# RWKV stage: projections in the order keys, r, values, with two pairs of heads prepared beside them

### What does this kernel compute?

```python
# h: normalised input, hs: h shifted by one token; mix(c) = h + (hs - h) * mu[c]
r = mix(R) @ w_rkv[0];  k = mix(K) @ w_rkv[1];  v = mix(V) @ w_rkv[2]      # 512x1024 @ 1024x1024
w = w0 + tanh(mix(W) @ w1) @ w2          # decay, low rank 64
a = sigmoid(a0 + (mix(A) @ a1) @ a2)     # low rank 64
g = sigmoid(mix(G) @ g1) @ g2            # gate, low rank 160
kk = unit_norm_per_head(k * k_k);  k = k * (1 + (a - 1) * k_a)
# 16 heads of 64: state S = S*exp(-exp(-0.5)*sigmoid(w)) - (S kk)(kk a)^T + v k^T;  y = S r
y = group_norm(y) + sum(r * k * r_k) * v;  x = x + (y * g) @ w_o
```

### Which lines change?

The order of the projections becomes k, r, v. The low-rank products of decay and a go beside the second half of the keys, the key norms beside the keys too, and the gate's beside r. Pair 0 is prepared and its triangle made beside r; GpSimd inverts its diagonal blocks beside v; pair 1 is prepared beside v. The core begins at `invert(0)`, with no rounds ahead. The bonus term (r, k, r_k) becomes steps of its own, and `rest(0)`, the last step for pair 1 and the preparation of pair 2 stand beside `invert(0)`. The small weights w2 and a2 are loaded in two parts, the first before the projections. `rest(j)` also turns v.

```diff
-    for name, c in (("v", 2), ("r", 0), ("k", 1)):
+    for name, c in (("k", 1), ("r", 0), ("v", 2)):
...
+def strips_by_tile(k, stage, i, outs, xh, xl, x_signal, x_event, k0, nk, kt_all, after_strip):
+    pe, s, wh, wl = k.pe, k.s, k.Wh[i % 2], k.Wl[i % 2]
+    for kt in range(k0, k0 + nk):
+        pe.wait_ge(*x_signal.at(x_event(kt)))
+        for o in range(4):
+            w = slice((kt - k0) * 512 + o * P, (kt - k0) * 512 + o * P + P)
+            mm = mm3(pe, outs[o][:, :], wh[:, w], wl[:, w], xh[:, kt, :], xl[:, kt, :], kt == 0, kt == kt_all - 1)
...
 def rwkv_tensor(k):
...
+    def beside_k(n):
+        if n >= 8:
+            next(low)
+        if n >= 9:
+            add_norm(n - 9)
+
+    linear_tensor(k, "rwkv_k", "k", KT, 2, k.Hh, k.Hl, s.h_lo, lambda kt: (K_, kt), lambda o: (s.r_kept, ("k", o)), beside_k,
+                  by_tile=True)
+    head, first = head_tensor(k, 0), first_tensor(k, 0)
+
+    def beside_r(n):
+        if n == 0:
+            add_norm(KT - 1)
+            k.bank.give("knorm")
+        if n == 1:
+            run(head, 1)
+        if 4 <= n < 12:
+            next(low_g)
+        if n == 8:
+            run(head, 8)
+        if n == 11:
+            run(first, 1)
+
+    linear_tensor(k, "rwkv_r", "r", KT, 2, k.Hh, k.Hl, s.h_lo, lambda kt: (R_, kt), lambda o: (s.r_kept, ("r", o)), beside_r)
+    bonus, head, first = bonus_tensor(k, 0), head_tensor(k, 1), first_tensor(k, 1)
+
+    def beside_v(n):
+        if n == 5:
+            run(bonus, 2)
+            run(head, 1)
+        if n == 9:
+            run(head, 8)
+        if n == 13:
+            run(first, 1)
...
 def rwkv_vector(k):
...
+    run(head, 2)
+    shift_vector(k, (G_, 6))
+    run(head, 2)
+    shift_vector(k, (G_, 7))
+    run(first, 2)
     mix_vector(k, V_, range(KT))
...
+    bonus, head, first = bonus_vector(k, 0), head_vector(k, 1), first_vector(k, 1)
+    run(bonus, 1)
+    run(head, 4)
+    run(bonus, 2)
+    run(head, 8)
+    run(first, 2)
...
 def rwkv_scalar(k, mlp_stage):
...
+    act.dma_start(k.W2[0][0:HD, :], k.io["rwkv_w2"][0][:, 0:2 * P]).then_inc(*s.lora_loaded.tick())
+    act.dma_start(k.W2[0][HD:P, :], k.io["rwkv_a2"][0][:, 0:2 * P]).then_inc(*s.lora_loaded.tick("lora"))
...
+            cut_hi(k, min(k.turn("act", "v") + 1, last))
+            if (g, k0) == (0, 0):
+                run(head, 4)
+            if (g, k0) == (0, 4):
+                run(head, 1)
...
 def rwkv_gpsimd(k):
...
     linear_gpsimd(k, "r", KT, 2)
     last = k.place["pool"] + 3
-    for _ in range(4):
-        cut_lo(k, min(k.turn("pool", "k") + 1, last))
+    for n in range(4):
+        cut_lo(k, min(k.turn("pool", "v") + 1, last))
+        if n == 0:
+            pool.wait_ge(*s.mixed.at((V_, KT - 1)))
+            pool.memset(k.LT[1], 0.0).then_inc(*s.cleared.tick(("lt", 1)))
+            invert_blocks(k, 0)
...
-    for j in range(-2, KT + 1):
-        parts = []
-        if j >= 0:
-            parts.append((invert(j), INVERT) if j < KT else (gates(), GATES))
+    last_bonus = prepare[2](k, 1)
+    for j in range(KT + 1):
+        parts = [(invert(j), INVERT) if j < KT else (gates(), GATES)]
         if j >= 1:
             parts.append((states(j - 1), STATES))
         if j < KT:
...
+            steps = [(rest(j), REST)] + ([(last_bonus, BONUS)] if j == 0 else [])
+            if j + 2 < KT:
+                steps += [(f(k, j + 2), n) for f, n in zip(prepare, (HEAD, FIRST, BONUS))]
+            parts.append((chain(*(f for f, _ in steps)), sum(n for _, n in steps)))
+        weave(*parts)
...
 def core_gpsimd(k):
...
+    pool.wait_ge(*s.knorm.at(KT - 1))
+    put_odd_rows(0)
+    pool.wait_ge(*s.linear.at(("rwkv_v", 1, NB - 1)))
+    clear(0)
+    for j in range(1, KT):
+        invert_blocks(k, j)
+        if j == 1:
+            clear(1)
+        put_odd_rows(j)
```

More of the change, by code:

```diff
@@ L543, in linear_tensor @@
             i, wh, wl = take_weights(k, name)
+            if by_tile and cg == 0:
+                strips_by_tile(k, stage, i, outs, xh, xl, x_signal, x_event, k0, nk, kt_all, after_strip)
+                strips += 4
+                n_pieces += 1
+                if after_piece:
+                    after_piece(n_pieces - 1)
+                continue
             for o in range(4):
@@ L1576, in low_wa_tensor @@
     pe.wait_ge(*s.low_loaded.at("all"))
-    for c, at in ((W_, 0), (A_, HD)):
-        out = take(k, ("low", c), s.low_act, c, keep=True)
-        for j in range(KT):
+    outs = {c: take(k, ("low", c), s.low_act, c, keep=True) for c in (W_, A_)}
+    for j in range(KT):
+        for c, at in ((W_, 0), (A_, HD)):
             pe.wait_ge(*s.mixed.at((c, j)))
-            pe.matmul(out[at:at + HD, :], k.WA[:, j, at:at + HD], mixed(k, (c, j))[:, :], start=(j == 0),
+            pe.matmul(outs[c][at:at + HD, :], k.WA[:, j, at:at + HD], mixed(k, (c, j))[:, :], start=(j == 0),
                       stop=(j == KT - 1)).then_inc(*s.low.tick((c, j)))
-            if j == KT - 1:
+        if j == KT - 1:
+            for c in (W_, A_):
                 k.bank.give(("low", c))
-            yield
+        yield
 def low_g_tensor(k):
@@ L1632, in mix_scalar, with run @@
         if c == R_:
[L1633 to L1634 removed]
+            k.act.wait_ge(*k.s.linear.at(x_used("rwkv_k", 2, j)))
+        if c == V_:
             k.act.wait_ge(*k.s.linear.at(x_used("rwkv_r", 2, j)))
         k.act.activation(k.Hh[:, j, :], mixed(k, (c, j))[:, :], ACT.Copy).then_inc(*k.s.h_hi.tick((c, j)))
+def run(steps, n):
+    for _ in range(n):
+        next(steps, None)
 def rwkv_tensor(k):
@@ L1647, in rwkv_tensor @@
             i, wh, wl = take_weights(k, "v")
-            for kt in range(k0, k0 + 4):
-                if g == 0:
+            tiles = [(t, kt) for t in range(NB) for kt in range(k0, k0 + 4)] if k0 else [
+                (t, kt) for kt in range(k0, k0 + 4) for t in range(NB)]
+            for n, (t, kt) in enumerate(tiles):
+                if g == 0 and n < 4 and k0 or g == 0 and not k0 and t == 0:
                     pe.wait_ge(*s.h_lo.at((V_, kt)))
[L1651 to L1667, removed]
-    knorm = take(k, "knorm", s.prep, "rn", keep=True)
-    pe.wait_ge(*s.rwkv_loaded.at("rwkv"))
[L1671 to L1674, removed]
@@ L1695, in rwkv_vector @@
                                  in1=k.bank["rwkv", "rstd"][:, :], op0=ALU.mult, op1=ALU.mult).then_inc(*s.rw_h.tick(j))
-    mix_vector(k, V_, range(KT))
[L1697 to L1716, removed]
+    mix_vector(k, K_, range(KT))
+    dve.tensor_scalar(k.omka[:, :], k.vecs[:, ka0:ka0 + KT], -0.5, 1.0, ALU.mult, ALU.add).then_inc(*s.prep.tick("omka"))
+    for n, name in enumerate(("rwkv_w0", "rwkv_a0", "rwkv_k_a")):
+        at = VAT[name]
+        dve.tensor_scalar(k.half[:, n * KT:n * KT + KT], k.vecs[:, at:at + KT], 0.5, None,
+                          ALU.mult).then_inc(*s.prep.tick(("half", n)))
+    for mix in LOW_WA[:12]:
+        shift_vector(k, mix)
+    mix_vector(k, R_, range(4))
+    for mix in LOW_WA[12:]:
+        shift_vector(k, mix)
+    mix_vector(k, R_, range(4, KT))
+    dve.wait_ge(*s.lora_loaded.at("lora"))
+    dve.wait_ge(*s.knorm.at(KT - 1))
+    dve.tensor_scalar(k.RN[:, :], k.bank["knorm"][0:16, :], 1e-24, None, ALU.max).then_inc(*s.prep.tick("rn"))
+    shift_vector(k, (G_, 0))
+    shift_vector(k, (G_, 1))
+    dve.wait_ge(*s.rw_root.at("rn"))
+    dve.reciprocal(k.RN[:, :], k.RN[:, :]).then_inc(*s.prep.tick("rn_root"))
+    head, first = head_vector(k, 0), first_vector(k, 0)
+    run(head, 2)
+    shift_vector(k, (G_, 2))
+    run(head, 2)
+    shift_vector(k, (G_, 3))
+    run(head, 2)
+    shift_vector(k, (G_, 4))
+    run(head, 2)
+    shift_vector(k, (G_, 5))
+    run(head, 2)
+    shift_vector(k, (G_, 6))
+    run(head, 2)
+    shift_vector(k, (G_, 7))
+    run(first, 2)
+    mix_vector(k, V_, range(KT))
+    bonus, head, first = bonus_vector(k, 0), head_vector(k, 1), first_vector(k, 1)
[4 more added lines that the diff above has]
+    run(first, 2)
 def rwkv_scalar(k, mlp_stage):
@@ L1727, in rwkv_scalar @@
[L1727 to L1740, removed]
@@ new lines, in begin_r, with beside_r @@
+    def begin_r(n):
+        if n == 2:
+            mix_scalar(k, R_, range(4))
+    linear_scalar(k, "k", KT, 2, keep_k, begin_r)
+    for c, rows, fn in ((W_, slice(0, HD), ACT.Tanh), (A_, slice(HD, P), ACT.Copy)):
+        act.wait_ge(*s.low.at((c, KT - 1)))
+        act.activation(k.TWA[rows, :], k.bank["low", c][rows, :], fn).then_inc(*s.low_act.tick(c))
+    mix_scalar(k, R_, range(4, KT))
+    head = head_scalar(k, 0)
+    def beside_r(n):
+        if n == 0:
+            act.wait_ge(*s.prep.at("rn"))
+            act.activation(k.RN[:, :], k.RN[:, :], ACT.Sqrt).then_inc(*s.rw_root.tick("rn"))
+            run(head, 4)
+        if n == 1:
+            run(head, 1)
@@ L1766, in rwkv_scalar @@
[L1766 to L1774, removed]
+    head = head_scalar(k, 1)
     for g in range(2):
         for k0 in range(0, KT, 4):
```

(183 more changed lines are left out.)

352 lines of the change are left out of this document (158 added, 194 removed).

### Where does the old version spend its time?

How to read it: one execution, slowest core, us unless ns; L and a number is a source line. 1 busy time by engine, 2 the same in 40 slices (tenths; PEclk the granted TensorE clock), 3 DMA queues, 4 the chain that set the end, 5 groups by cost and what they waited for, 6 DMA issues and landing times.

```text
span 2689.1 us, 29853 instructions
## 1 busy us (share of the span) xinstructions
PE 2466.3 (92%) x12002; PEld 1922.9 (72%) x12002; DVE 1018.6 (38%) x1664; ACT 841.9 (31%) x1239; POOL 1064.8 (40%) x592
## 2 busy tenths in 40 slices
PE   7989999998997689989999989999969986999997
PEld 5666788886565466657888868888857765788885
DVE  3674420224742576354203232202254554321224
ACT  3344431332232233333313332312232352322221
POOL 5577444443232443124444433444334313344431
PEclk9999999998998699989999999999979978899998
DMA  4210223224121222122322222333222202133320
GB/s 148 63 32 23 88 95 104 100 94 151 47 65 59 46 46 48 34 94 81 105 97 94 94 80 83 104 94 94 65 77 96 84 1 78 52 105 95 94 94 32
DMA packets 166913, 210.79 MB, mean 78 GB/s; under 512 B 30517, under 2 KB 97546, under 8 KB 166442
## 3 DMA queue, kind: packets, MB, share of 16 engines
q1 hardware_dynamic: 165520, 205.91, 24.3%
q10 hardware_dynamic: 1258, 2.98, 0.4%
HBM read 199.69 MB, written 9.97 MB: 78 GB/s over the span
## 4 chain that ended last, share of the span: by engine, by line
PE 80%; DVE 10%; ACT 4%; issue 3%; POOL 2%; DMA 1%; SPq 0%; ACTq 0%; DVEq 0%; POOLq 0%
PE bank L520 23%; PE bank L522 22%; PE bank L521 22%; DVE h_lo L617 1%; PE bank L1912 1%; DVE score L914 1%; POOL prob L1036 1%; PE bank L1966 1%; DVE top L911 1%; DVE ssq L649 1%; ACT scratch L634 1%; DVE scratch L1506 1%; PE bank L2656 1%; PE bank L690 1%; DVE diag L681 1%
## 5 line engine op out<-in xcount | busy, mean ns | idle before, releaser
L503 POOL TENSOR_TENSOR w_lo<-raw,w_hi 128x2048 fp32r<-128x2048 f32 (+2 forms) x174 | 789.6, 4539 | 1270.9 <-ACT w_hi L472 1270.9
L520 PE MATMUL bank<-h_hi,w_lo 128*128 128x512 f32 x1832 | 736.2, 402 | 53.7 <-DVE h_lo L617 34.6
L522 PE MATMUL bank<-h_hi,w_hi 128*128 128x512 f32 x1832 | 722.5, 394 | 0.0
L521 PE MATMUL bank<-h_lo,w_hi 128*128 128x512 f32 x1832 | 722.3, 394 | 0.0
L472 ACT ACTIVATE w_hi<-raw 128x2048 fp32r<-128x2048 f32 (+2 forms) x174 | 327.1, 1881 | 793.0 <-PE bank L522 793.0
L520 PEld LDWEIGHTS bank<-h_hi,w_lo 128*128 128x128 f32 x1832 | 349.4, 191 | 162.3 <-issue 40.6
L521 PEld LDWEIGHTS bank<-h_lo,w_hi 128*128 128x128 f32 x1832 | 350.0, 191 | 74.6 <-issue 3.8
L522 PEld LDWEIGHTS bank<-h_hi,w_hi 128*128 128x128 f32 x1832 | 349.3, 191 | 74.3
L520 PE MATMUL bank<-u_hi,w_lo 128*128 128x512 f32 x512 | 199.2, 389 | 0.0
L522 PE MATMUL bank<-u_hi,w_hi 128*128 128x512 f32 x512 | 199.2, 389 | 0.0
L521 PE MATMUL bank<-u_lo,w_hi 128*128 128x512 f32 x512 | 199.2, 389 | 0.0
(11 more groups left out here) (391 smaller groups left out, 2998.4 us busy)
## 6 DMA issues: line engine op xcount, KB each, us to landing
raw<-in_w_ffn_in SPq DMA_DIRECT2D x88, 512.0 KB, 4.7
raw<-in_mlp_w_up SPq DMA_DIRECT2D x32, 1024.0 KB, 5.5
raw<-in_mlp_w_down SPq DMA_DIRECT2D x32, 1024.0 KB, 5.0
raw<-in_w_ffn_out SPq DMA_DIRECT2D x20, 1024.0 KB, 5.0
raw<-in_rwkv_w_rkv SPq DMA_DIRECT2D x12, 1024.0 KB, 5.0
raw<-in_w_mix_in SPq DMA_DIRECT2D x12, 1024.0 KB, 5.1
raw<-in_dsa_w_in SPq DMA_DIRECT2D x8, 1024.0 KB, 5.3
raw<-in_dsa_w_o SPq DMA_DIRECT2D x8, 512.0 KB, 6.2
```

What stands on the lines that cost most here:

```text
L503: pool.tensor_tensor(k.Wl[w][:, 0:n], raw[:, 0:n], k.Wh[w][:, 0:n], ALU.subtract).then_inc(*s.w_lo.tick(i))
L520: pe.matmul(out, wl, xh, start=first, stop=False)
L521: pe.matmul(out, wh, xl, start=False, stop=False)
L522: return pe.matmul(out, wh, xh, start=False, stop=last)
```

### How fast was the old version?

| | us |
|---|---|
| three runs, median | 2692.11 |
| lowest and highest | 2687.97, 2695.17 |
| profiled execution, its own time | 2690.41 |
| its span in the profile | 2689.1 |

### Did it help?

New time over old: 1.0046, so close to no change.

| | before | after |
|---|---|---|
| median of five runs, us | 2692.11 | 2703.90 |
| lowest and highest, us | 2687.01, 2696.16 | 2701.73, 2710.46 |
| ratio, 95% interval | | 1.0046 [1.0026, 1.0065] |
| profiled execution, its own time, us | 2690.41 | 2710.46 |
| its span, us | 2689.1 | 2709.1 |

The kernel became slower by about half a per cent. The profiled execution after is the slowest of its five, so the profile shows 20.0 us where the medians differ by 11.8.

The account below looks back on a forecast made before the run. It took TensorE to bound the projections and latency the kernel behind them. Terms -53 + 8 + 5 + 2 = -38 gave about 2654 us, 2652 with round 0 a little shorter; range 2638 to 2670.

Parts of the forecast that it names:

- The serial chain: Between last projection matmul and pair 0's first inversion level: preparation, triangle, GpSimd's block inversion; moved beside r and v, removes nearly 53 us.
- VectorE was idle beside r and v: In the projections: VectorE does nothing in the stretch before their end, so the chain can run there.
- What comes back to the projections: Work and stalls landing on TensorE in the projections: 8 us, plus 5, plus 2.
- 8 us of matmuls: On TensorE: for each of two pairs about four passes of triangle-product size, 1.06 us each, some 8 us.
- 5 us of waiting for GpSimd's cuts: In v: GpSimd's 15.5 us inversion queues ahead of the third piece's cut; v may wait 3 to 7 us.
- 2 us for late tiles: In the projections: late tiles of r and v, beside mutual waits of ScalarE and VectorE, may cost some 2 us more.
- The core's rounds: In the core: round 0 must also do `rest(0)`, but at full clock; counted 0, with round 0 a little shorter.
- The way to the slow side: In r and v: GpSimd and ScalarE hold back weight cuts, TensorE loses 53 us again, about 2705; slower by over 0.3%: 0.02.

### Why was the prediction wrong?

The main cause of the measured outcome: the change did not only move the preparation of two pairs; it also cut and ordered anew the steps of all the rounds that follow in the core. In the new order TensorE waits more, and in each of rounds 1 to 5 (a round runs from one pair's first inversion product to the next pair's) the granted clock falls from 1.00 to 0.50 (from 2.4 to 1.2 GHz) for some 17 us. These five rounds grew by 49.6 us, from 152.9 to 202.5, and round 0 by 8.7, which together is more than the 44.3 us that the core starts earlier. With the old steps put back for pairs 2 to 7, and the rest of the change kept, rounds 2 to 5 were back at 29.9 to 30.8 us (in the profiled execution, the fastest of four) and the kernel took 2663.1 us, 0.9887 [0.9853, 0.9921] of the kernel before, where the change as it stands took 2703.9 (1.0046). That time lies inside the range that was forecast, 2638 to 2670.

- **The serial chain leaves the path: right.** The prediction took 53 us off, from the last projection matmul to the first inversion product. That stretch went from 53.3 to 0.8 us. That VectorE was idle beside r and v was read from one stretch near the end of the last projection; it holds for the last 48 us before the core (0.00 us busy from 799.0 to 847.4), not for the 62 us ahead of 785, where it was busy 28.2.
- **What comes back to the projections: right in kind, too large.** 8 us of matmuls, 5 us of waiting for GpSimd's cuts and 2 us for late tiles were predicted, 15 in all; the projections grew by 8.2 us. The wait for the third weight piece of v, behind GpSimd's inversion, was 3.9 us where 3 to 7 were forecast; another of 3.6 us came at the start of v, where ScalarE cut late. In all, TensorE's waits for the low parts of the weights grew from 1.9 to 7.5 us; its busy time grew by only 3.5 us, from 178.7 to 182.2, not by 8.
- **The core's rounds: the step that failed.** The prediction counted 0 for them, with round 0 rather shorter, since it would start at full clock. It read the core as the old code from another starting point and asked only what round 0 must do in addition. The rounds cost 58.3 us, and round 0 ran at a granted clock of 0.71, not at full. Two things were in the diff to be seen: `rest` got an eighth step, which shifts every later step of the weave, and the bonus product went from the middle of the head to behind the triangle. And one thing was in the trace: round 0 of the kernel before ran at a granted clock of 0.52 and the rounds after it at 1.00, so that half clock was at hand in this code.
- **Why the clock and not the waits is the larger part.** Of the 49.6 us, 35.0 are the same matmuls taking longer (174.6 us busy against 139.6, 1,440 matmuls both times, by the rows of the rounds), and 14.6 are more idle time, part of which also comes from what runs at half clock. When the changed kernel got two matmuls of no use in TensorE's longest wait, with the order on all other engines left, the clock stayed up in three of five rounds, these took 33.2 to 34.5 us in place of 40.0 to 40.8, and the kernel took 2676.7 us.
- **That an order of steps alone can do it.** In the kernel before, one VectorE subtraction per round, moved one step later so that it stood behind two additions, made ScalarE copy a product late, let TensorE wait 2.04 us, and the half clock came in all of rounds 1 to 5: 36.8 to 40.3 us a round in place of about 30.6, and 2736.2 us for the kernel, 1.0158 [1.0143, 1.0174]. In three of the five the clock fell 0.2 to 1.3 us ahead of that wait, so the order is shown as the cause there, and the wait is not.
- **But it was not that one instruction in the changed kernel.** Moved back there by itself it gave 2696.2 us; the rounds still took 38.5 to 40.0. With the eighth step of `rest` taken out the kernel took 2687.9 us; with the bonus product back in the head as well, 2667.9. So, undone in this order, of the 41 us between 2703.9 and 2663.1 about 16 come with the step, 20 with the place of the bonus product, and the last 5 are within what the runs scatter.
- **The way to the slow side.** The prediction named 2705 us for the case that GpSimd and ScalarE hold back the cuts of weights. The time came out there, but not so: TensorE's waits for cut weights grew by 5.6 us in all. That the measured 2703.9 is close to 2705 is luck.
- **Round 0.** It has no state product in it, and its 8.7 us have another beginning: TensorE's idle time in it grew from 5.5 to 12.9 us. A VectorE operation that takes 0.43 us elsewhere took 3.07 while GpSimd cleared a buffer, and TensorE waited 5.24 us for the additions behind it. Timeline of the kernel after:

```profile
869.70 3.07 DVE L2007 TENSOR_SCALAR scratch<-scratch 128x512 f32<-128x512 f32 x1 [1.82 <-ACT scratch L2068]
...
869.80 2.69 POOL L2440 MEMSET rw_g<- 128x1536 f32 x2
...
875.01 1.12 PE L2200 MATMUL bank<-rw_h,x_t 128*64 128x64 f32 x16 [5.24 <-DVE rw_h L2336]
```

The Trainium skill says of this, in "SBUF — State Buffer", section "Who interferes with whom", that a VectorE instruction in a two-port mode contends with GpSimd for one shared pair of ports, and that the one issued first holds the pair to its end while the other is blocked. The traces agree with the blocking: the slow operation ends at 872.77 us, just behind GpSimd's clearing at 872.49, and in four more runs it took 2.09 to 3.04 us and ended 0.27 to 0.29 us behind the clearing too. Which of the two was issued first the records do not settle (VectorE's starts 0.10 us ahead here), and none shows the mode. In the kernel with the old steps put back, the same operation came ahead of the clearing and took 0.43 us; TensorE waited 2.22 us for the additions and round 0 took 30.5 us in place of 35.8. That run also moved other steps, so it does not price the collision alone. Its timeline:

```profile
863.25 0.43 DVE L2201 TENSOR_SCALAR scratch<-scratch 128x512 f32<-128x512 f32 x1 [1.20 <-ACT scratch L2268]
...
865.88 2.69 POOL L2570 MEMSET rw_g<- 128x1536 f32 x2
```

Of the clock the Trainium skill says, in "TensorE: Matmul & The Clock Gate", section "HAM oscillation — how this bites in real kernels", that a monitor of TensorE's activity halves its clock in a loop whose matmuls take less time than the transfers that it waits for, so that each pass starts at half rate again. The trace agrees in the pattern, since the clock fell and came back once in each of the five rounds, and not in the condition: TensorE was idle for 27.9 of the 202.5 us, its longest wait was 2.1 us, and it waited for ScalarE and VectorE.

What stays open: which property of TensorE's work decides. The kernel before waits 1.05, 0.78, 0.26 and 0.48 us within 8 us of each round and keeps its clock; the changed kernel with the subtraction moved back waits 0.81 and 0.78 us within 2 us and loses it; with the eighth step of `rest` taken out it waits 1.05, 0.71 and 0.25 us at the places of the kernel before, and loses it as well. So neither the longest wait nor their sum tells the two apart. The old steps also came back with their old buffers for the bonus product. The run that undid only the eighth step of `rest` and the place of the bonus product kept the new buffer for its result and took 2667.9 us; for its operand no run separated buffer and order. The last 6.0 us, behind round 5, were not taken apart.

### What carries over to other kernels?

Where several chains of work are woven by position, a step added or moved in one of them shifts the others everywhere, so a change to the head of a loop has to be priced in its steady rounds too: list the waits of the busiest engine in one round before and ask which of them the new order lengthens. Look at the granted clock of the round beside its busy share: here rounds with the same short waits kept full clock in one order of steps and lost it in another, and in the changed kernel a lost clock meant some 17 us at half rate in each round. So the waits alone do not say what a new order will cost. A cheap test of what the clock takes is to fill the longest wait with matmuls of no use.

### What did the hardware show that was not expected?

Two added matmuls per round, 2 us of work, made the kernel 27 us faster (2703.9 to 2676.7), because the granted clock then stayed at 1.00 in three of rounds 1 to 5 and at 0.95 in the other two, where it had been 0.79.

The same order of steps lost the clock in one round and kept it in the next: 32.5, 36.4, 42.3, 32.5 and 39.9 us in one execution. With work that sits at this edge, single executions of one kernel differed by 15 us (2667.2 to 2682.7). The kernel before is not far from it: of 13 executions in one session ten took 2687.7 to 2695.8 us at a mean granted clock of 0.948 to 0.951, and three took 2703.0 to 2703.1 at 0.944 or 0.945. No trace shows where those three lost it.
